# Modulation weights as 128-row slabs of 2048 columns, in buffers not yet in use

## What was changed

Three parts. The first third of the modulation weights (shift1, scale1) is loaded as eight slabs of 128 rows by 2048 columns (1 MB, 8 KB per row) into ring buffers 4, 5, 3 and two tiles that have no contents yet, and the first three pieces of the input projection go straight into ring buffers 0 to 2. The middle third follows as eight slabs into a free pair of tiles and the same ring buffers, once the first slabs are used; the last third comes as four pieces of two slabs each through the ring. In the products each of the four column tiles of TensorE takes its own 512 columns of a slab, with the same 128 rows, so that sums of rows are completed in PSUM. GpSimd's clears wait until the slabs there are used, VectorE waits for two slabs before it writes k_f, and the middle slabs are taken up at three places between the projections (2, 4 and 2 slabs), where there were four (one piece each).

```diff
-        stream = [('ada', j) for j in range(4)]
-        stream += [('in', 3), ('in', 1), ('ada', 4), ('in', 0), ('ada', 5), ('in', 2), ('ada', 6), ('in', 4), ('ada', 7)]
-        stream += [('in', j) for j in (5, 7, 6)]
-        stream += [('ada', 8 + j) for j in range(4)]
+        stream = [('in', j) for j in (3, 1, 0, 2, 4, 5, 7, 6)]
+        stream += [('ada', j) for j in range(4)]
...
+        first_rows = [ring_piece(slot, half) for slot in (4, 5, 3) for half in range(2)]
+        first_rows += [at_slot(n, f"first_rows{n}", [P, 2 * D])[:, :] for n in (22, 12)]
+        mid_rows = [at_slot(n, f"mid_rows{n}", [P, 2 * D])[:, :] for n in (4, 9)]
+        mid_rows += [ring_piece(slot, half) for slot in (4, 5, 3) for half in range(2)]
...
+            for k in range(KT):
+                if k == 4:
+                    sp.wait_ge(S("rows_in"), 16 * NROWDMA)
+                sp.dma_start(first_rows[k], ada_view[:, k, 0:2 * D]).then_inc(*ada_landing(k))
...
+            for n in range(SRING):
+                load_piece(n)
+            sp.wait_ge(S("xnT"), 4)
+            for k in range(KT):
+                if k >= 2:
+                    sp.wait_ge(S("ada_used"), (4, 4, 6, 6, 7, 8)[k - 2])
+                else:
+                    sp.wait_ge(S("ss_ready"), TT)
+                sp.dma_start(mid_rows[k], ada_view[:, k, 2 * D:4 * D]).then_inc(*ada_landing(k))
+            for n in range(SRING, NS):
+                load_piece(n)
...
+            pool.wait_ge(S("ada_used"), KT + 6)
             g.memset(LR[:, :, :, :], 0.0).then_inc(S("LR_zero"), 1)
+            pool.wait_ge(S("ada_used"), 2 * KT)
             for t in (Td, TdT):
...
             dve.wait_ge(S("exps"), 6)
+            dve.wait_ge(S("ada_used"), KT + 2)
             shift(1, 1)
...
-            def ada_rows(j, row, first, last_, b=4):
-
-                n = where[('ada', j)]
-                pe.wait_ge(*loaded(n))
-                for half in range(2):
-                    for q in range(CT):
-                        k = CT * half + q
-                        i = mm(bank[b][q * CAP:(q + 1) * CAP, :], csw[:, k, NROWS - 1 - row:NROWS - 1 - row + CAP],
-                               raw[:, slot_of(n), k, :], start=first and half == 0, stop=last_ and half == 1)
+            def ada_rows(k, rows, b):
+
+                for q in range(CT):
+                    i = mm(bank[b][q * CAP:(q + 1) * CAP, :], csw[:, k, :], rows[:, q * NC:(q + 1) * NC],
+                           start=k == 0, stop=k == KT - 1)
                 i.then_inc(S("ada_used"), 1)
...
             for j in range(4):
                 turn_x(j)
-                ada_rows(j, j, j == 0, j == 3)
+                for k in (2 * j, 2 * j + 1):
+                    pe.wait_ge(*ada_landed(k, 0))
+                    ada_rows(k, first_rows[k], 4)
...
             for n in range(5):
                 project(n)
-            mid_rows(0)
+            next_rows((0, 1))
...
             for n in range(5, 10):
                 project(n)
-            mid_rows(1)
+            next_rows((2, 3, 4, 5))
...
             project(12)
+            next_rows((6, 7))
...
             project(14)
-            mid_rows(2)
...
             for n in range(15, 18):
                 project(n)
-            mid_rows(3)
             project(18)
```

More of the change, by code:

```diff
@@ L58 @@
 WO_BANK = (4, 7, 2, 3)
-RING_ORDER = (1, 3, 4, 5, 2, 0)
+RING_ORDER = (2, 3, 4, 5, 0, 1)
 ORDER = (12, 13, 14, 15, 4, 5, 6, 7, 0, 1, 2, 3, 8, 9, 10, 11, 16, 17, 18, 19, 20, 21, 22, 23, 28, 29, 30, 24, 25, 26, 27)
@@ L220, in build @@
         ncum = tail("ncum", [NH, T])
-        csw = tail("csw", [P, KT, CAP + NROWS - 1])
+        csw = tail("csw", [P, KT, CAP])
+        selm = tail("selm", [P, 3 * CT])
         sumsel = tail("sumsel", [P, NROWS])
@@ L324, in used, with ada_landing, ada_landed, ring_piece @@
                 return S("p_mm"), max(place_of[m] for m in range(4 * j, min(4 * j + 4, INT))) + 1
-            return {'ada': (S("ada_used"), j + 1), 'out': (S("wo_mm"), 3 + j)}[kind]
+            return {'ada': (S("ada_used"), 2 * KT + 2 * j + 2), 'out': (S("wo_mm"), 3 + j)}[kind]
+        ada_view = wview(w_ada[0])
+        def ada_landing(k):
+            return S(f"ada_loaded{k // 2 if k < 6 else k - 3}"), 16
+        def ada_landed(k, part):
+            return ada_landing(k)[0], (part + 1) * (32 if k < 6 else 16)
+        def ring_piece(slot, half):
+            return raw[:, slot, 4 * half:4 * half + 4, :].rearrange("p k n -> p (k n)")
+        first_rows = [ring_piece(slot, half) for slot in (4, 5, 3) for half in range(2)]
+        first_rows += [at_slot(n, f"first_rows{n}", [P, 2 * D])[:, :] for n in (22, 12)]
+        mid_rows = [at_slot(n, f"mid_rows{n}", [P, 2 * D])[:, :] for n in (4, 9)]
+        mid_rows += [ring_piece(slot, half) for slot in (4, 5, 3) for half in range(2)]
         def gu_done(i, u):
@@ L397, in _, with load_piece @@
             sp.dma_start(x_sb[:, :, :], x[0].rearrange("(t p) n -> p t n", p=P)).then_inc(S("x_in"), 16)
-            for n, (kind, j) in enumerate(stream):
+            for k in range(KT):
+                if k == 4:
+                    sp.wait_ge(S("rows_in"), 16 * NROWDMA)
+                sp.dma_start(first_rows[k], ada_view[:, k, 0:2 * D]).then_inc(*ada_landing(k))
+            def load_piece(n):
+                kind, j = stream[n]
                 if n >= SRING:
                     sp.wait_ge(*used(n - SRING))
[L401 to L408, removed]
+                into = S(f"w_loaded{n % SRING}")
+                if kind == 'ada':
+                    sp.dma_start(raw[:, slot_of(n), :, :].rearrange("p k n -> p (k n)").rearrange("p (k n) -> p k n", k=2),
+                                 ada_view[:, 2 * j:2 * j + 2, 4 * D:6 * D]).then_inc(into, 16)
+                else:
+                    src = {'in': w_in, 'out': w_out}[kind][0]
+                    w = min(NC, src.shape[1] - j * NC)
+                    sp.dma_start(raw[:, slot_of(n), :, 0:w], wview(src)[:, :, j * NC:j * NC + w]).then_inc(into, 16)
+            for n in range(SRING):
[4 more added lines that the diff above has]
+                    sp.wait_ge(S("ada_used"), (4, 4, 6, 6, 7, 8)[k - 2])
+                else:
+                    sp.wait_ge(S("ss_ready"), TT)
+                sp.dma_start(mid_rows[k], ada_view[:, k, 2 * D:4 * D]).then_inc(*ada_landing(k))
+            for n in range(SRING, NS):
+                load_piece(n)
+            ring_free = {2: used(NS - 3), 3: (S("tx_mm"), 3), 4: (S("y_mm"), 3), 5: (S("y_mm"), 3)}
             for cc in range(KT):
@@ L482, in _ @@
             step(g.memset(csw[:, :, :], 0.0))
+            step(g.memset(selm[:, :], 0.0))
             g.memset(ones[:, :], 1.0).then_inc(S("consts"), 1)
@@ L519, in _ @@
             pool.wait_ge(S("ncum_ready"), 1)
[L520 to L523, removed]
+            pool.dma_start(cum_d.rearrange("(h t) -> h t", t=T), ncum[:, :]).then_inc(S("cum_moved"), 16)
+            pool.wait_ge(S("cum_moved"), 16)
+            pool.dma_start(cumb[:, :, :].rearrange("p h t -> p (h t)"), cum_d.partition_broadcast(P)).then_inc(S("cum_moved"), 16)
+            pool.wait_ge(S("cum_moved"), 32)
             for part in range(4):
@@ L605, in _ @@
             act_e.dma_start(g2_sb[:, :], g2[0]).then_inc(S("lora_in"), 16)
-            act_e.dma_start(bfc[:, :], b_f.rearrange("o h -> h o")).then_inc(S("bf_in"), 16)
+            act_e.dma_start(bfc[:, :], b_f.rearrange("o h -> h o")).then_inc(S("lora_in"), 16)
             act_e.wait_ge(S("x_in"), 16)
@@ L616, in _ @@
             a.activation(csil[:, :], colof('c', 0, 8), ACT.Sigmoid).then_inc(S("csig"), 1)
-            act_e.wait_ge(S("ada_used"), 4)
+            act_e.wait_ge(S("ada_used"), KT)
             a.activation(first4[:, :], bank[4][:, :], ACT.Copy).then_inc(S("quarters_ready"), 1)
@@ L634, in take_tile @@
                 else:
-                    act_e.wait_ge(S("bf_in"), 16)
+                    act_e.wait_ge(S("lora_in"), 16 * 4)
                     i = a.activation(fz[:, :], bank[n % 2][0:NH, 0:T], ACT.Identity, bias=bfc[:, 0:1])
@@ L684, in _ @@
                 take_tile(n)
-            act_e.wait_ge(S("ada_used"), 8)
+            act_e.wait_ge(S("ada_used"), 2 * KT)
             a.activation(mid4[:, :], bank[4][:, :], ACT.Copy).then_inc(S("quarters_ready"), 1)
             act_e.wait_ge(S("tm_src"), 3)
-            act_e.dma_start(brows[:, :], b_ada[0, 2 * D:].rearrange("(r n) -> r n", n=NC)).then_inc(S("brows_in"), 16)
+            act_e.dma_start(brows[:, :], b_ada[0, 2 * D:].rearrange("(r n) -> r n", n=NC)).then_inc(S("lora_in"), 16)
             def take_tm(n):
@@ L756, in _ @@
             soften(4)
-            act_e.wait_ge(S("ada_used"), NADA)
+            act_e.wait_ge(S("ada_used"), 3 * KT)
             a.activation(last8[:, :], bank[3][:, :], ACT.Copy).then_inc(S("quarters_ready"), 1)
@@ L950, in _ @@
             dve.wait_ge(S("consts"), 2)
```

(36 more changed lines are left out.)

## The program it belongs to

```python
def modulate(h, shift, scale):
    return h * (1 + scale[:, None, :]) + shift[:, None, :]
...
    c_act = jax.nn.silu(c)
    mod = c_act @ w_ada[l] + b_ada[l]                      # (1, 1024) @ (1024, 6144)
    shift1, scale1, gate1, shift2, scale2, gate2 = jnp.split(mod, N_MOD, axis=-1)
    h = modulate(rms_norm(x, norm1_g[l]), shift1, scale1)
    p = h @ w_in[l]                                        # (256, 1024) @ (1024, 3848)
    y_rwkv = rwkv7_mix(p[..., :RWKV_COLS], ...)
    y_fox = fox_mix(p[..., RWKV_COLS:], ...)
    y = jnp.concatenate([y_rwkv, y_fox], axis=-1) @ w_out[l]
    x = x + gate1[:, None, :] * y
    h = modulate(rms_norm(x, norm2_g[l]), shift2, scale2)
    x = x + gate2[:, None, :] * moe_ffn(h, w_router[l], b_router[l], w_gate_up[l], ...)
```

## Baseline

| what | value |
| --- | --- |
| median of 3 runs | 1274.07 us |
| span of the profiled execution | 1271.2 us |
| PE busy | 1078.4 us (85%) |
| DVE busy | 310.4 us (24%) |
| ACT busy | 183.9 us (14%) |
| POOL busy | 103.2 us (8%) |
| moved by DMA | 456.75 MB, mean 359 GB/s |
| first gate-up load of the experts issued | 235.87 us |
| first gate-up product of the experts | 318.29 us |

### Its profile

The page is one execution under the profiler, slowest core; times in us unless marked ns, Lnnn a source line. Parts: engine busy times, 40 slices in busy tenths (PEclk is TensorE's granted clock), DMA queues, the critical chain, the costliest instruction groups (busy, mean ns, idle before and its releaser), DMA issues.

```text
span 1271.2 us, 28616 instructions
## 1 busy us (share of the span) xinstructions
PE 1078.4 (85%) x11084; PEld 512.0 (40%) x11085; DVE 310.4 (24%) x869; ACT 183.9 (14%) x397; POOL 103.2 (8%) x210
## 2 busy tenths in 40 slices
PE   3998999989996667666999999986769799969996
PEld 1676777735441122222444444431114144424443
DVE  0245444458221111111222222221112122212222
ACT  2230124333110000000111111110001011101112
POOL 8100002020000000000000100000000000000000
PEclk9998999999997777777999999997779799979999
DMA  9646324887999999999999989999999999999765
GB/s 350 230 141 225 133 99 169 317 324 297 420 422 423 421 422 421 422 423 421 422 423 421 422 344 423 421 421 423 421 421 423 421 421 422 422 421 421 296 270 209
DMA packets 81168, 456.75 MB, mean 359 GB/s; under 512 B 7062, under 2 KB 8192, under 8 KB 31824
## 3 DMA queue, kind: packets, MB, share of 16 engines
q1 hardware_dynamic: 74704, 417.91, 80.7%
q10 hardware_dynamic: 4976, 33.10, 6.3%
q0 software_dynamic: 1456, 5.28, 1.3%
HBM read 455.20 MB, written 1.07 MB: 359 GB/s over the span
## 4 chain that ended last, share of the span: by engine, by line
PE 49%; SPq 20%; DMA 18%; DVE 7%; issue 3%; ACT 2%; ACTq 1%; DVEq 0%
PE bank L1935 18%; SPq L367 14%; DMA raw<-in_w_gate_up 10%; PE bank L1948 9%; PE bank L1496 7%; DMA dn<-in_w_down 5%; SPq L371 4%; PE bank L1819 2%; PE bank L1908 2%; DMA odd<-in_w_gate_up 2%; PE bank L1957 2%; DMA raw<-in_w_ada 1%; PE bank L1461 1%; DVE aT L1390 1%; DVE gated L1375 1%
## 5 line engine op out<-in xcount | busy, mean ns | idle before, releaser
L1935 PE MATMUL bank<-raw,xT 128*32 128x512 f32 x1600 | 221.2, 683 | 81.9 <-DMA raw<-in_w_gate_up 69.6
L1935 PE MATMUL bank<-odd,xT 128*32 128x512 f32 x1664 | 213.1, 652 | 40.4 <-DMA odd<-in_w_gate_up 40.4
L1375 DVE TENSOR_TENSOR gated<-bank,bias_i 128x256 f32<-128x256 f32 x51 | 21.7, 425 | 614.5 <-PE bank L1957 614.5
L1935 PEld LDWEIGHTS bank<-raw,xT 128*32 128x32 f32 x1600 | 49.8, 115 | 237.4 <-DMA raw<-in_w_gate_up 142.2
L843 ACT ACTIVATE evg<-bank 128x512 f32<-128x512 f32 x51 | 30.4, 597 | 716.2 <-PE bank L1935 716.2
L1935 PEld LDWEIGHTS bank<-odd,xT 128*32 128x32 f32 x1664 | 54.9, 113 | 181.9 <-issue 93.1
L570 POOL TENSOR_TENSOR gatehot<-onehot,gates 128x128 f32<-128x128 f32 x102 | 54.8, 556 | 895.8 <-PE bank L1924 869.6
L1948 PE MATMUL bank<-raw,aT 128*32 128x256 f32 x2016 | 119.7, 380 | 8.7 <-DVE aT L1390 6.3
L1496 PE MATMUL bank<-hT,raw 128*128 128x256 f32 (+1 forms) x496 | 115.7, 392 | 2.3 <-ACT hT L623 2.3
L1496 PEld LDWEIGHTS bank<-hT,raw 128*128 128x128 f32 (+1 forms) x496 | 94.3, 193 | 21.5 <-issue 6.5
L1948 PEld LDWEIGHTS bank<-raw,aT 128*32 128x32 f32 x2016 | 62.4, 110 | 59.2 <-DVE aT L1390 16.3
(11 more groups left out here) (406 smaller groups left out, 823.0 us busy)
## 6 DMA issues: line engine op xcount, KB each, us to landing
raw<-in_w_gate_up SPq DMA_DIRECT2D x128, 1024.0 KB, 28.5
odd<-in_w_gate_up SPq DMA_DIRECT2D x128, 1024.0 KB, 26.5
raw<-in_w_down SPq DMA_DIRECT2D x49, 1024.0 KB, 27.3
dn<-in_w_down SPq DMA_DIRECT2D x48, 1024.0 KB, 28.7
raw<-in_w_down ACTq DMA_DIRECT2D x31, 1024.0 KB, 9.0
raw<-in_w_ada SPq DMA_DIRECT2D x12, 2048.0 KB, 9.2
raw<-in_w_in SPq DMA_DIRECT2D x7, 2048.0 KB, 12.8
raw<-in_w_out SPq DMA_DIRECT2D x2, 2048.0 KB, 9.4
```

The costliest lines, as they stand in the source:

```text
L1375: body.step("gate", tt(gated[:, :, :, :], turned[:, :, 0:2, :], bias_i[:, :, 0:2].unsqueeze(3).to_broadcast([P, 4, 2, CAP]), ALU.add))
L1935: g = mm(bank[0][j * CAP:(j + 1) * CAP, :], xT[:, u % 2, u // 2, :], gu_slab(u, p)[:, j * NC:(j + 1) * NC], start=u == 0, stop=u == KT - 1)
```

## Expected

Bound to about 235 us by a chain mostly on TensorE, with two waits for modulation pieces, then by the experts' stream; 1.8 + 1.7 + 1.9 + 4.2 = 9.6 us saved gave 1264.5 us, range 1257 to 1271.

## On the chip

The edit saved 0.97% of the run time.

The changed kernel takes 1260.99 us (median of 4 runs, 1260.27 to 1263.64), the kernel before 1273.3 us beside it: a ratio of 0.9903, 95% interval 0.9879 to 0.9927, so 12.3 us less by the medians. The execution profiled after the change was the slowest of its four (span 1261.8 us); against the span of before, 1271.2 us, that leaves 9.4 us to trace.

What follows compares the result with a forecast made beforehand.

Steps and rivals of the forecast that it cites:

- The experts' stream follows the early chain: From about 235 us the experts' weights stream nearly without a break; whatever the early chain saves moves the whole rest forward.
- The opening's loads: Opening 8.4 MB stream: 8 KB rows reach 422 GB/s against about 387, 19.9 us instead of 21.7, 1.8 us saved.
- fewer products after the last arrival: End of the opening: 8 matmuls remain after the last arrival instead of 16 taking 3.32 us at low clock, 1.7 saved.
- One middle piece (1.9 us) hides in waits: The piece at 109.97 us (1.92 us) moves into TensorE's waits at 81.92 (1.18 us) and 98.26 (1.90 us).
- The last middle piece: At 126.49 us, 2.31 us of waiting and 1.92 of work go, as middle slabs land by about 65 us; 4.2 saved.
- The rival: Clear (6.92 us) at about 81 us stops VectorE, middle products run at low clock: 12.5 us lost, about 1277; slower 0.07.
- The rival's other half: The four middle groups of products run at the low clock's 3.32 us and not 1.92; part of the 12.5 us lost.

## Looking back

### Why the prediction held in its total, but not in all its terms

The main cause of the measured outcome is that the first two thirds of the modulation weights, loaded into free buffers, no longer wait for the ring, so that the middle third's products can be put into waits that TensorE has anyway. With the old pieces of 512 columns put into the new buffers and places, the kernel took 1265.91 us, 0.9941 of the kernel before, and reached the first RWKV score 9.30 us sooner than the kernel before, of 11.48 for the whole change; with the slab form alone, in the old ring, it took 1273.63 us, 1.0012. In what follows, the lead is how much earlier the changed kernel reaches a point than the kernel before.

- *The experts' stream follows the early chain.* This held. The forecast was that what the chain in front of the experts saves moves the rest forward. The lead at the first RWKV score is 11.48 us, at the first gate-up load 10.10, at the end 9.4, and the waits for gate-up weights are almost the same (114.0 us against 110.0).
- *The opening's loads, 1.8 us from faster streaming of 8 KB rows.* This step failed. The last products of the first third began at 29.94 us, against 30.09: 0.15 us won. The stream was not faster there (370 GB/s from 12 to 24 us, against 372; the slabs of the middle third moved at 421 from 48 to 60 us, where the old pieces with 2 KB rows, loaded early in their place, moved at 387), and the last slab landed at about 29.2 us, 0.8 sooner than the last piece before. Nor was TensorE bound by the slabs any longer. It began late, as 17 small parameter loads beside the slabs had landed at 16.4 us instead of 11.6, and then it worked until 31.9 us without a wait. Letting these loads in sooner (landed at 10.6 us) did not win the time either: the weight stream paused meanwhile, and TensorE then waited 2.08 us for a slab.
- *1.7 us from fewer products after the last arrival.* The forecast was 8 products left at the lower clock. The mechanism was another one: the 16 products stayed together and took 1.92 us, the time at full clock, instead of 3.32; in front of them TensorE had worked without a break since 19.8 us, where before it had waited 2.91 us for the last piece. With 0.6 us won in the steps behind them the opening brought 2.1 us where 3.5 were summed.
- *One middle piece (1.9 us) hides in waits.* The mechanism was right, the size was not: the waits that it filled had also cost clock. Before, TensorE stood idle 1.90 us for VectorE's reciprocal, and the clock granted from 96 to 108 us was 0.72; the products and two projections behind took 2.08 + 9.77 us. With slabs in that wait, 0.57 us idle, the clock was 1.00 and they took 1.47 + 7.17: 3.2 us that the sum had not. With these two slabs moved two projections back, idle time (2.42 us), a low clock (0.74) and slow projections (9.21 us for the two) returned, and the kernel took 0.9943 of the time before, not 0.9903.
- *The last middle piece, 2.31 us of waiting and 1.92 of work.* Right: from the sums in front of it to the first score the lead grew from 6.95 to 11.48 us, 4.5 us for 4.2 forecast.
- *The rival, VectorE standing still for GpSimd's clear.* Its mechanism came true: four operations took 7.32 us instead of 1.14. Its price, the whole 6.9 us of the clear, did not: VectorE had 5.57 us of waiting for a projection shortly behind, and 0.5 us reached TensorE. The rival's other half, the middle slabs' products at the lower clock, did not come: they took 1.92 us for a group of 16, and 3.64 for 32.
- *Not foreseen:* 2.8 of the 11.48 us were given back before the first gate-up product. One stretch without a named cause grew from 0.75 to 2.12 us (below), and four products at 298 us took 3.35 us instead of 1.98, at a granted clock of 0.76 against 1.00. With the small loads let in sooner, and all else the same, those four took 1.98 us, so that this second loss is not shown to belong to the change.

The sum was 9.6 us; the medians say 12.3 (interval about 9 to 15), the traces 9.4. The total is nearer than its terms, and that is luck: the opening was 1.4 us too high, the clock's 3.2 us were missing, and 2.8 us were lost later, errors that nearly cancel.

### What to carry to other kernels

A ring keeps loads waiting for the work in front of them; buffers that stand empty at the start take the first loads out of that order, and what is then there early can be worked off in waits that exist anyway. Size such a wait by more than its own length: where TensorE stood idle 1.9 and 2.4 us for VectorE in two of the kernels here, the products after it ran slower and cost 3 us more; in a third, idle for 1.90 us at the same place, they did not. Before moving a clear to another time, look at what the other engine has there: here 6.2 us of standing still cost 0.5, since a wait of 5.57 us lay behind it and took up the rest.

### What the runs showed of the hardware

**Small loads beside large rows.** With the same 5 MB issued ahead of the wait for them (the input and 4 MB of weights), the 17 small parameter loads landed at 11.6 and 12.4 us in the two kernels with 2 KB rows and at 15.7 to 16.4 us in the three with 8 KB rows; with only one slab ahead, at 10.6. The form alone, in the old ring, gave 16.4. In the first 20 us SyncE's queue moved 6.02 MB in 2732 packets before the change and 6.05 MB in 947 after it. The Trainium skill, "DMA: Bandwidth & Descriptors", section "Queues, rings and completion order", says that each DMA engine takes turns between its queues and hands over only after a whole packet; the landings and the longer packets agree with that, though no run changed the packets alone.

**VectorE beside GpSimd.** VectorE's TENSOR_TENSOR that overlapped the start of the clear took its usual 1.22 us, while the first TENSOR_SCALAR operation behind it stood still until the clear had ended. The four of them took 7.32 us in each of the four kernels that clear there, and 1.14 in the two that clear early. The Trainium skill, "SBUF — State Buffer", section "Who interferes with whom", says that `tensor_scalar` can enter a two-port mode in which it and a GpSimd operation shut each other out of a shared port for a whole instruction, and that `tensor_tensor` has no such mode; these rows agree (7.32 against 1.14 us, and 1.22 against 1.23).

**The clock does not fall after every wait.** The three kernels that left 1.85 to 2.42 us idle before the reciprocal's products or before the sums of squares each show one low stretch between 84 and 110 us (granted clocks of 0.72, 0.74 and 0.86 over 12 us), and the three with less than 0.9 us there show none. But with slabs in the old ring the clock fell at the earlier place, and after the 1.90 us at the later one two projections took 7.17 us at full clock. Which of such waits lowers the clock stays open.

**A stretch with no cause in the records.** TensorE's timeline before, then after, at the same place of the attention scores:

```profile
223.87 0.71 PE L1703 MATMUL bank<-pf 64*128 64x128 f32 x5 [0.75 <-issue]
```

```profile
213.76 0.71 PE L1748 MATMUL bank<-pf 64*128 64x128 f32 x5 [2.12 <-issue]
```

With the small loads sooner it was 2.12 us as well, with two slabs taken up later 1.02, with the old pieces in the new buffers 0.47, and with slabs in the old ring 0.20. What makes it longer stays open, as does the low clock at 298 us.
